# Activated projections leave PSUM at once, the decay exponentials go to short-lived banks, and a list scheduler that weighs what hangs on each operation

## The edit

Tanh and silu of the two projections go from their banks to SBUF tiles `tz` and `tq`, and the banks end there. The two Exp of a prompt unit write new banks `e2` and `e1`, each read once by the VectorE product recorded next, rather than overwriting `lf` and `C`. `tz`, `tq`, `lf` and `C` exist twice; before, `lf` and `C` existed three times. A fifth column of `gin` and `G` replaces a column that the second Exp left in `C`. In the first pass the x tiles are loaded as float32 from the SyncE queue into the buffers of the sample states, and transposed as float32; before, GpSimd's queue loaded and cast them to bfloat16. The scheduler's priority is the recorded position less the estimated length, in microseconds, of the longest chain behind the operation; three of its constants change (PEN is what a table load counts when candidates are compared, 1.5 times its cost before).

```diff
-    RESERVE = 3
-    SLACK = 0.25
+    RESERVE = 2
+    SLACK = 0.05
+    PEN = 0.5
+    TAIL = 1.0
...
+        tail = [0.0] * len(ops)
+        for o in reversed(ops):
+            tail[o.i] = (o.cost + (2.0 + o.nbytes / self.DMABW if o.dma else 0.0)) + max([tail[u] for u in o.users], default=0.0)
+        if self.TAIL:
+            for o in ops:
+                o.prio -= self.TAIL * tail[o.i]
...
-                    cands.append((s + 1.5 * pen, o.prio, i, s + pen))
+                    cands.append((s + self.PEN * pen, o.prio, i, s + pen))
...
+        XSF = [S0[0][0], S0[0][1], S0[1][0], S0[1][1]]
...
+        def x_first(j, row0, stg):
+            rows = 128 if j < 8 else 64
+            src = xp[row0:row0 + rows, :] if j < 8 else xs[0:rows, :]
+            S.dma("sp", stg[0:rows, :], src, stg, True, rows * 4096, early=400)
+            xb = XT[j] if j < 8 else XTS
+            for half in range(2):
+                b = bank(True)
+                T([lambda t, kc=half * 4 + q, q=q, b=b: t.transpose(b.v(rows, 128, q * 128), stg[0:rows, kc * 128:(kc + 1) * 128],
+                                                                   identF[0:rows, 0:rows]) for q in range(4)], (stg, identF), (b,), 0.46)
...
-            tz = proj(1)
-            A(lambda a: a.activation(out=tz.v(N), in_=tz.v(N), func=AF.Tanh, scale=-0.5), (tz,), (tz,), c_act(N), "tanh")
-            tq = proj(0)
-            A(lambda a: a.activation(out=tq.v(N), in_=tq.v(N), func=AF.Silu), (tq,), (tq,), c_act(N), "silu")
+            tz, tq, tg, lf = f["tz"], f["tq"], f["tg"], f["lf"]
+            b = proj(1)
+            A(lambda a, b=b: a.activation(out=tz[:, 0:N], in_=b.v(N), func=AF.Tanh, scale=-0.5), (b,), (tz,), c_act(N), "tanh")
+            b = proj(0)
+            A(lambda a, b=b: a.activation(out=tq[:, 0:N], in_=b.v(N), func=AF.Silu), (b,), (tq,), c_act(N), "silu")
...
-            f = {nm: F[nm, u % 2] for nm in ("rs", "osq", "Ke", "Tb", "Pst")}
-            f.update({nm: F[nm, u % 3] for nm in ("lf", "C", "A", "B", "V", "gin", "G")})
+            f = {nm: F[nm, u % 2] for nm in ("tz", "tq", "lf", "C", "rs", "osq", "Ke", "Tb", "Pst")}
+            f.update({nm: F[nm, u % 3] for nm in ("A", "B", "V", "gin", "G")})
...
-            A(lambda a: a.activation(out=L3, in_=Dt, func=AF.Exp, bias=lbc[:, 64 + h:65 + h]), (C, lbc), (lf,), 0.72, "exp")
-            A(lambda a: a.activation(out=Dt, in_=Dt, func=AF.Exp, scale=-1.0), (C,), (C,), 0.63, "exp")
-            A(lambda a: a.activation(out=G[:, 0:4], in_=gin[:, 0:4], func=AF.Exp), (gin,), (G,), 0.2, "exp")
-            V(lambda v: v.scalar_tensor_tensor(out=Bb[:], in0=tz.v(), scalar=1.0, in1=lf[:], op0=ALU.add, op1=ALU.mult),
-              (tz, lf), (Bb,), c_dve(512))
...
+            e2 = bank()
+            A(lambda a: a.activation(out=e2.v().rearrange("p (c t) -> p c t", t=128), in_=Dt, func=AF.Exp, bias=lbc[:, 64 + h:65 + h]), (C, lbc), (e2,), 0.72, "exp")
+            V(lambda v: v.scalar_tensor_tensor(out=Bb[:], in0=tz[:], scalar=1.0, in1=e2.v(), op0=ALU.add, op1=ALU.mult),
+              (tz, e2), (Bb,), c_dve(512))
+            e1 = bank()
+            A(lambda a: a.activation(out=e1.v().rearrange("p (c t) -> p c t", t=128), in_=Dt, func=AF.Exp, scale=-1.0), (C,), (e1,), 0.63, "exp")
+            V(lambda e: e.tensor_tensor(out=Ab[:], in0=tq[:], in1=e1.v(), op=ALU.mult), (tq, e1), (Ab,), c_dve(512))
+            A(lambda a: a.activation(out=G[:, 0:5], in_=gin[:, 0:5], func=AF.Exp), (gin,), (G,), 0.2, "exp")
```

More of the change, by code:

```diff
@@ L445, in b16 @@
             F[nm, k] = c0v.get("%s%d" % (nm, k), [128, 512], BF16)
-        f32("lf", 0)
+        for nm in ("tz", "tq", "lf"):
+            f32(nm, 0)
         F["C", 0] = c0v.get("C0", [128, 520], F32)
@@ L453, in build_nc @@
             b16(nm, 0)
[L454 to L457, removed]
+        for nm in ("tz", "tq", "lf", "tg"):
+            f32(nm, 1)
         F["C", 1] = c0v.get("C1", [128, 520], F32)
@@ L473, in build_nc @@
         for k in range(1):
-            for nm in ("tg", "lf", "C", "rs"):
+            for nm in ("tz", "tq", "tg", "lf", "C", "rs"):
                 SF[nm, k] = c0v.get("s%s%d" % (nm, k), [128, 64], F32)
@@ L537, in lnload @@
             S.dma("sp", LNB[:], lnb[l, 0, :].partition_broadcast(128), LNB, True, 524288)
+        def x_first(j, row0, stg):
[7 more added lines that the diff above has]
+                                                                   identF[0:rows, 0:rows]) for q in range(4)], (stg, identF), (b,), 0.46)
+                dst = xb[:, half * 4:half * 4 + 4, :]
+                src_ = lambda b=b: b.v().rearrange("p (a b) -> p a b", b=128)[:, :, 0:rows]
+                if half == 0:
+                    A(lambda a, dst=dst, src_=src_: a.activation(out=dst, in_=src_(), func=AF.Copy), (b,), (xb,), c_act(rows * 4))
+                else:
+                    V(lambda v, dst=dst, src_=src_: v.tensor_copy(out=dst, in_=src_()), (b,), (xb,), c_dve(rows * 4))
         def x_tile(j, row0, stg):
@@ L585, in proj @@
                 return b
-            tg, lf = f["tg"], f["lf"]
-            tz = proj(1)
-            A(lambda a: a.activation(out=tz.v(N), in_=tz.v(N), func=AF.Tanh, scale=-0.5), (tz,), (tz,), c_act(N), "tanh")
-            tq = proj(0)
-            A(lambda a: a.activation(out=tq.v(N), in_=tq.v(N), func=AF.Silu), (tq,), (tq,), c_act(N), "silu")
+            tz, tq, tg, lf = f["tz"], f["tq"], f["tg"], f["lf"]
[3 more added lines that the diff above has]
+            A(lambda a, b=b: a.activation(out=tq[:, 0:N], in_=b.v(N), func=AF.Silu), (b,), (tq,), c_act(N), "silu")
             b = proj(3)
             A(lambda a, b=b: a.activation(out=tg[:, 0:N], in_=b.v(N), func=AF.Silu), (b,), (tg,), c_act(N), "silu")
-            A(lambda a: a.activation(out=lf[:, 0:N], in_=tz.v(N), func=AF.Ln, scale=nc1, bias=c0), (tz, lbc), (lf,), c_act(N) + 0.2, "ln")
+            A(lambda a: a.activation(out=lf[:, 0:N], in_=tz[:, 0:N], func=AF.Ln, scale=nc1, bias=c0), (tz, lbc), (lf,), c_act(N) + 0.2, "ln")
             ntile = 1 if samp else 4
@@ L601, in l0_front @@
             V(lambda v, b=b: v.tensor_copy(out=Vt[0:rows, 0:ntile * 128], in_=b.v(ntile * 128, rows)), (b,), (Vt,), c_dve(ntile * 128))
-            return tz, tq
         def l0_prompt(u, sbi, h, bi):
             N = 512
-            f = {nm: F[nm, u % 2] for nm in ("rs", "osq", "Ke", "Tb", "Pst")}
-            f.update({nm: F[nm, u % 3] for nm in ("lf", "C", "A", "B", "V", "gin", "G")})
+            f = {nm: F[nm, u % 2] for nm in ("tz", "tq", "lf", "C", "rs", "osq", "Ke", "Tb", "Pst")}
+            f.update({nm: F[nm, u % 3] for nm in ("A", "B", "V", "gin", "G")})
             f["tg"] = F["tg", u % 3]
             xt = xt_raw[:, :, bi * 512:(bi + 1) * 512]
-            tz, tq = l0_front(h, N, xt, XT[bi * 4:bi * 4 + 4], f, False)
+            l0_front(h, N, xt, XT[bi * 4:bi * 4 + 4], f, False)
             first = sbi == 0 and bi == 0
-            tg, lf, C, Ab, Bb, Vt, gin, G, Ke, Tb, Pst, rs, osq = [f[k] for k in (
-                "tg", "lf", "C", "A", "B", "V", "gin", "G", "Ke", "Tb", "Pst", "rs", "osq")]
+            tz, tq, tg, lf, C, Ab, Bb, Vt, gin, G, Ke, Tb, Pst, rs, osq = [f[k] for k in (
+                "tz", "tq", "tg", "lf", "C", "A", "B", "V", "gin", "G", "Ke", "Tb", "Pst", "rs", "osq")]
             Dm = C[:, 1:517].rearrange("p (c t) -> p c t", t=129)
@@ L620, in l0_prompt @@
                                                        op0=ALU.add, op1=ALU.mult) for n in range(4)], (scm, lf), (C,), 1.55, port=True)
-            P(lambda e: e.tensor_tensor(out=gin[:, 0:4].rearrange("p (c o) -> p c o", o=1), in0=Dm[:, :, 0:1],
-                                        in1=C[:, 0:516].rearrange("p (c t) -> p c t", t=129)[:, :, 0:1], op=ALU.subtract), (C,), (gin,), 0.2)
-            A(lambda a: a.activation(out=L3, in_=Dt, func=AF.Exp, bias=lbc[:, 64 + h:65 + h]), (C, lbc), (lf,), 0.72, "exp")
-            A(lambda a: a.activation(out=Dt, in_=Dt, func=AF.Exp, scale=-1.0), (C,), (C,), 0.63, "exp")
-            A(lambda a: a.activation(out=G[:, 0:4], in_=gin[:, 0:4], func=AF.Exp), (gin,), (G,), 0.2, "exp")
-            V(lambda v: v.scalar_tensor_tensor(out=Bb[:], in0=tz.v(), scalar=1.0, in1=lf[:], op0=ALU.add, op1=ALU.mult),
-              (tz, lf), (Bb,), c_dve(512))
-            V(lambda e: e.tensor_tensor(out=Ab[:].rearrange("p (c t) -> p c t", t=128), in0=tq.v().rearrange("p (c t) -> p c t", t=128), in1=Dt, op=ALU.mult),
-              (tq, C), (Ab,), c_dve(512))
+            P(lambda e: e.tensor_tensor(out=gin[:, 0:5], in0=C[:, 1:518:129], in1=C[:, 0:517:129], op=ALU.subtract), (C,), (gin,), 0.2)
+            e2 = bank()
[6 more added lines that the diff above has]
+            A(lambda a: a.activation(out=G[:, 0:5], in_=gin[:, 0:5], func=AF.Exp), (gin,), (G,), 0.2, "exp")
             b = bank()
@@ L666, in l0_prompt @@
             sout, sbuf2 = (SC[h][:], SC[h]) if bi else (nxt[:, 0, :], nxt)
```

(25 more changed lines are left out.)

## The computation

```python
def hgrn2_recurrence(q, log_f, v, s0):          # chunks of the sequence, per head
    def step(s, inp):
        qn, lfn, vn = inp
        kn = -jnp.expm1(lfn)                    # input key 1 - f
        cum = jnp.cumsum(lfn, axis=2)           # log decay from the chunk's start
        q_dec = qn * jnp.exp(cum)
        k_inv = kn * jnp.exp(-cum)
        scores = jnp.where(causal, q_dec @ k_inv.T, 0.0)
        o = scores @ vn + q_dec @ s
        k_end = kn * jnp.exp(cum_last - cum)
        return jnp.exp(cum_last) * s + k_end.T @ vn, o
    ...

def hgrn2_branch(x, s0, w_in, lb, gnorm, w_out):
    q, f_logit, i_in, gate = jnp.split(x @ w_in, 4, axis=-1)
    q = jax.nn.silu(q)
    log_f = log(lb + (1 - lb) * sigmoid(f_logit))
    o, s_new = hgrn2_recurrence(q, log_f, i_in, s0)
    o = o * lax.rsqrt(jnp.mean(jnp.square(o), -1, keepdims=True) + LN_EPS) * gnorm
    return (o * jax.nn.silu(gate)) @ w_out, s_new
```

## The kernel as it stood

| what | before |
|---|---|
| median of three executions | 1569.73 us |
| fastest of the three | 1506.85 us |
| the profiled execution's own time | 1506.17 us |
| its span (slowest core, the profile's) | 1505.1 us |
| spans of the eight cores | 1479.1 to 1505.1 us |
| TensorE busy | 1338.7 us (89%) |
| VectorE busy | 931.3 us (62%) |
| ScalarE busy | 832.1 us (55%) |
| GpSimd busy | 573.2 us (38%) |

### Profiler output for the unedited kernel

One profiled execution on the slowest core, in us unless ns is written; L12 is line 12 of the kernel. 1 busy time (PEld: TensorE's weight loads), 2 busy tenths in 40 slices (PEclk: granted clock), 3 DMA queues, 4 the chain that ended last, 5 costly groups with the idle time before them and its releaser, 6 DMA issues.

```text
span 1505.1 us, 25226 instructions; the slowest of 8 cores (1479.1 to 1505.1 us)
## 1 busy us (share of the span) xinstructions
PE 1338.7 (89%) x9592; PEld 715.4 (48%) x9592; DVE 931.3 (62%) x1930; ACT 832.1 (55%) x1468; POOL 573.2 (38%) x709
## 2 busy tenths in 40 slices
PE   4888877898989999999988898888879998999997
PEld 2544454555544444444555554555444444443443
DVE  1677666567667236746756668668767732474467
ACT  1877677887833344532267777777773343443310
POOL 4266443433321334751024434344431131575400
PEclk9998898999999999999999999899989998997999
DMA  8467655533333940793335445354524293219112
GB/s 151 112 127 153 150 117 98 100 57 57 57 81 69 139 76 15 98 173 67 119 79 88 68 81 85 89 143 116 142 59 128 69 147 58 43 33 136 29 42 77
DMA packets 61253, 140.34 MB, mean 93 GB/s; under 512 B 5584, under 2 KB 32208, under 8 KB 61136
## 3 DMA queue, kind: packets, MB, share of 16 engines
q0 software_dynamic: 42304, 81.03, 35.6%
q1 hardware_dynamic: 18832, 57.71, 12.1%
HBM read 192.73 MB, written 27.00 MB: 146 GB/s over the span
## 4 chain that ended last, share of the span: by engine, by line
PE 56%; ACT 17%; DVE 13%; DMA 6%; POOL 5%; issue 2%; ACTq 0%; POOLq 0%; DVEq 0%
PE PS L318 56%; DMA WBIG<-wv 5%; ACT L593 2%; DVE ARENA L617 2%; DVE ARENA L619 2%; POOL ARENA L821 2%; ACT ARENA L676 2%; ACT ARENA L593 2%; DMA WH<-wia 1%; DVE ARENA L819 1%; ACT ARENA L679 1%; ACT ARENA L623 1%; ACT ARENA L592 1%; DVE ARENA L626 1%; DVE ARENA L660 1%
## 5 line engine op out<-in xcount | busy, mean ns | idle before, releaser
L318 PE MATMUL PS<-XT,WH 128*128 128x512 bf16 x2560 | 619.3, 396 | 20.5 <-ACT ARENA L679 10.3
L318 PEld LDWEIGHTS PS<-XT,WH 128*128 128x128 bf16 x2560 | 250.3, 101 | 314.7 <-issue 68.7
L318 PE MATMUL PS<-WBIG,OT 128*128 128x512 bf16 x1024 | 226.7, 381 | 1.1 <-DVE XT L554 0.6
L318 PEld LDWEIGHTS PS<-WBIG,OT 128*128 128x128 bf16 x1024 | 99.5, 98 | 120.1 <-issue 5.2
L318 PE MATMUL PS<-ARENA 128*128 128x128 bf16 (+4 forms) x1360 | 116.4, 213 | 22.8 <-DVE ARENA L628 5.7
L318 PE MATMUL PS<-WBIG,XT 128*128 128x512 bf16 x512 | 122.8, 398 | 11.7 <-DMA WBIG<-wv 11.3
L747 DVE BATCH_NORM_STATS2 ARENA<-ARENA 128x6 f32<-128x512 f32 (+1 forms) x136 | 94.0, 691 | 60.7 <-ACT ARENA L815 57.2
L318 PE MATMUL PS<-WH,XT 128*128 128x128 bf16 x2048 | 129.2, 223 | 0.0
L318 PEld LDWEIGHTS PS<-WH,XT 128*128 128x128 bf16 x2048 | 122.2, 100 | 7.6 <-issue 0.7
L683 POOL TENSOR_TENSOR OT<-ARENA 128x512 bf16<-128x512 f32 x64 | 81.7, 1277 | 97.2 <-DVE ARENA L681 96.9
L663 POOL TENSOR_TENSOR ARENA<-ARENA 128x384 bf16<-128x384 f32 (+1 forms) x64 | 63.2, 988 | 139.9 <-DVE ARENA L660 139.4
(11 more groups left out here) (153 smaller groups left out, 2118.7 us busy)
## 6 DMA issues: line engine op xcount, KB each, us to landing
WH<-wia POOLq DMA_DIRECT2D x64, 512.0 KB, 7.2
ARENA<-s SPq DMA_DIRECT2D x32, 512.0 KB, 4.9
sso<-ARENA SPq DMA_DIRECT2D x32, 512.0 KB, 4.2
WH<-wuz POOLq DMA_DIRECT2D x32, 512.0 KB, 8.0
WBIG<-woa POOLq DMA_DIRECT2D x16, 512.0 KB, 5.8
ARENA<-xp SPq DMA_DIRECT2D x16, 512.0 KB, 3.4
WBIG<-wv POOLq DMA_DIRECT2D x16, 512.0 KB, 27.2
WBIG<-wob POOLq DMA_DIRECT2D x16, 512.0 KB, 16.2
```

The costliest lines, as they stand in the source:

```text
L318: return lambda t: t.matmul(out(), lhsT=lhsT, rhs=rhs, start=start, stop=stop, skip_group_check=True)
```

## Forecast, written ahead of the run

The prediction took no engine as full in layer 0, with TensorE nearest and kept idle by waiting in a fixed order for short chains. Sum: 1506 - 24 (Bb) - 8 (squares) - 7 (start) = 1467 us, range 1425 to 1510.

## Timing with the edit

Faster: a run takes 3.8% less time than it did.

The changed kernel took 1447.74 us as the median of four executions (1443.21 to 1599.6 us). The ratio to the kernel before is 0.9618, with a 95% interval of 0.9553 to 0.9683: 3.8% faster. Executions in which one die ran at a lower clock are left out of the ratios, not of the medians, so the text goes by ratios.

The account below looks back on a forecast made before the run.

Parts of the forecast that it names:

- two PSUM banks held too long: Layer 0: tz and tq hold two of eight banks through tanh, Ln, scans and Exp, keeping out the next unit's projections.
- the two layer-0 stages: Stages of 400 us each where the change was to act, with TensorE idle for 60 and 54 us.
- the start: First 40 us: first transposes wait 15.0 us for x; loads by another queue, without the cast, give back about 7 us.
- The term for Bb: Layer 0: of TensorE's 33.7 us waiting for the product that makes Bb, some 24 us go with banks given back early.
- The wait for the squares: Layer 0: of 20.1 us spent waiting for the squares, some 8 us go, hidden by more work to interleave.
- The rival: ScalarE: 60 more table loads, 77 us, mostly in the chains, giving about 1540 us; chance of slower by over 2% 0.11.

## Review

### Why the prediction was right about the time and wrong about the cause

The time was forecast as 1467 us with a range of 1425 to 1510, and the measured 1447.74 us lies in it: faster by 3.8% where 2.6% was forecast. The mechanism named, two PSUM banks held too long, was not the main one, and that the time came out inside the range is in good part luck.

**The main cause.** The gain comes from the order in which the scheduler puts the operations, and in it first from the lower price of a table load. With that price alone put back to 1.5, the changed kernel was only 0.75% faster than before (ratio 0.9925 instead of 0.9618). With SLACK (how much later than the earliest an operation may start and still be taken) and RESERVE (the idle banks kept from projections) alone put back, it was 1.4% faster (0.9862). The new order on the old operations was 2.1% faster (0.9787); the new operations with the old order were about 1.0% slower than before (1514.09 us in one execution, against 1499.6 us). The parts need one another, and their shares do not add up: the cheap price on the old operations and otherwise the old order gave nothing (1.0036), on the new operations it turned the loss of 1.0% into a gain of 1.4% (0.9862).

**Where the change acts.** The forecast named the two layer-0 stages and the start. It held for the second pass: the stage of the slowest core before,

```profile
744.00:1143.00 399.00, 344.73 (x3088) 207.06 (x3086) 270.13 (x672) 299.95 (x515) 161.57 (x208) 0.93 0.46 100
```

and after:

```profile
748.00:1105.00 357.00, 327.25 (x3080) 201.69 (x3078) 253.76 (x673) 326.50 (x540) 164.53 (x207) 0.97 0.53 108
```

TensorE was idle for 54 us of it before and for 30 after, ScalarE for 99 and 31. The same work is done in 42 us less, of which 25 are idle time and 17 busy time of TensorE. Of TensorE's clock the rows show a granted 0.93 before and 0.97 after, full speed being 2.4 GHz and the lower level 1.2 GHz; on the eight cores it is 0.93 before and 0.96 to 0.98 after. The first pass of layer 0 ended only 5 us earlier, which was not foreseen.

**The term for Bb, 24 us, was the step that failed.** The forecast took the longest wait of TensorE, for the product Bb, as caused by two banks held through Ln, scans and Exp, and let 24 of its 33.7 us go. It went to 26.6 us, 7 less; with the banks given back but the old order it grew to 53.9 us; and with the banks held as before but the new order it fell furthest, to 14.7 us. So this wait goes by the order, and the new operations, with the banks given back, shortened it in neither order. An order made with a dear price lets ScalarE wait for the next operation of the loaded table rather than load another and go on elsewhere. In the two kernels with the new operations that differ in nothing but the price, ScalarE was idle for 115 us of the second layer-0 stage with the dear price and for 48 us with the cheap one: it waited 22.9 against 3.0 us for scans ahead of the first Exp, and 35.9 against 1.8 us for projections ahead of tanh and silu. The wait for Bb over the span fell from 53.9 to 24.4 us. Shorter waits are not the whole account, though: with the cheap price alone on the old operations ScalarE's wait ahead of the first Exp fell as well, from 38.1 to 13.8 us over the span, and the wait for Bb from 33.7 to 24.2 us, and the time stayed (1.0036). What takes the gain back there was not found. With the new order the new operations, of which the early banks are a part, are worth 1.7% (0.9787 with the old operations, 0.9618 with the new).

**The other terms.** The wait for the squares fell by 11.4 us (20.1 to 8.7) where 8 were forecast, and that came with the new operations: it was 7.0 us with them and the old order, and 15.8 us with the old operations and the new order. The start was put at 7 us: the first transposes now wait 8.4 us for x and 4.7 us for GpSimd's set-up of identities and masks, 13.1 together against 15.0, and with the old start put back the ratio was 0.9638, not to be told from 0.9618. At 40 us TensorE had been busy for 6.0 us more with the new start than with the old one, but 5.2 of them are transposes that take longer as float32. So these three terms of the sum came to about 20 us, not 39. TensorE's idle time fell by 32 us over the span (166 to 134) and its busy time, which the sum left alone, by 25 us (1338.7 to 1313.5): the 128x512 matmuls on XT and WH went from 396 to 389 ns on average, at a granted clock of 0.959 rather than 0.948. On the median of the eight cores the busy time fell by 15 us; the rest is the choice of core, since each profile is of its slowest one. Two wrong sizes on one side and a term left out on the other gave a sum near the truth.

**The rival was priced with the wrong sign.** The strongest way to a slower kernel was said to be 60 more table loads, 77 us of ScalarE, and some 1540 us. There were 75 more, 96 us, and the time fell; the kernel with the fewest, 118 and otherwise the whole change, was only 0.75% faster than before. The forecast read a ScalarE busy for three quarters of the stage as one that would pass each load on to the chains; it did not ask what the idle quarter was waiting for. The trace of before shows where it stood: ScalarE waited some 19 us in each layer-0 stage for the scans ahead of the first Exp (total us, times, longest, over the span),

```profile
ACT ARENA L623 <- DVE ARENA L619: 38.1, 25, 2.9
```

and longer for TensorE.

The page "ScalarE activation tables: per-element evaluation and per-set limits" of the Trainium skill (section "What a function is on this engine") puts a table load at 1283 ns; this trace agrees, 1283 ns in each group. The page "ScalarE: Activation LUTs" of the Trainium skill (section "Table sets: the hidden batching unit") gives the rule to batch activation calls by set. By that rule the kernel with 118 loads should have beaten the one with 215; measured, it is the other way (0.9925 against 0.9618). In the pair above that differs in the price alone, the fewer loads (121 against 206) came with 67 us more of idle ScalarE in the second layer-0 stage.

**What stays open.** Whether SLACK or RESERVE holds their share was not tried separately, nor which of the new operations makes the old order slower or the new one faster: `lf` and `C` have two copies where they had three, and two more banks are taken in each unit, so the early banks by themselves were not measured. Why the first pass gained so little is not settled either. With the new order on the old operations it ended at 426 us, with the whole change at 433 (438 before), while the second layer-0 stage took 371 and 352 us: the new operations seem to cost the first pass some 7 us and to save 19 in the second. One place is seen on the slowest core, in this timeline (start, length, engine, line, operation):

```profile
284.19 1.95 PE L326 MATMUL PS<-WH,XT 128*128 128x128 bf16 x32
...
286.87 1.12 POOL L149 DMA_DIRECT2D WH<-wia  x2
...
296.54 0.58 PE L326 MATMUL PS<-SCO,ARENA 128*128 128x128 bf16 x4 [3.00 <-POOL ARENA L686]
...
297.34 4.90 PE L326 MATMUL PS<-XT,WH 128*128 128x512 bf16 x11
```

The weights of a head are asked for at 286.87 us, and no projection runs on TensorE between 286 and 297 us; in the 20 us from 280 on it is busy for 12.16 us, and the granted clock of that stretch is 0.72. What an earlier load would bring there was not tried.

### What to carry to other kernels

When an engine that is not full stands in the chain, ask what its idle time waits for before pricing more work on it: this kernel became 3.8% faster with 75 more table loads of 1283 ns, and 80 more on the old operations cost no time that could be measured (1.0036), since ScalarE had idle time to spend on them. A resource that a wait seems to point at (two PSUM banks here) need not be what the wait hangs on: the operations that free the banks early, put in alone, brought nothing, and the wait was shortest, 14.7 us, in a kernel that still held them. Where a change alters both the operations and the order, run each with the other's old half: here one gave 1514.09 us, a loss, and the other a ratio of 0.9787, and neither told the whole.

### What was not expected of the hardware

A change of table on ScalarE costs its 1283 ns and nothing beside it that the trace shows. Three instructions in a row on ScalarE (start, length) of the changed kernel:

```profile
275.46 0.82 ACT L617 ACTIVATE ARENA<-ARENA,lbc 128x512 f32<-128x512 f32 x1
...
276.30 1.28 ACT L616 ACT_TABLE_LOAD   x1
...
277.59 0.60 ACT L616 ACTIVATE ARENA<-PS 128x512 f32<-128x512 f32 x1
```

The load begins 0.02 us after the activation ahead of it has ended (275.46 + 0.82 = 276.28), and the next activation begins 0.01 us after the load.
